# Second experts in units of whole feature rows: products feature by feature, turns on VectorE, the last expert added by one-hot products

## What was changed

The weights come in 96 units through ten slots of 1.5 MB. A unit is two whole feature rows of the gate or up matrix for each partition (feature 8p + k on partition p, 11 KB in one piece), or three or two rows of the down matrix. The products go feature row by feature row, in slices of 352 columns for gate and up, the wide ones and the narrow ones of one row in turn; the gathered tokens are laid out to match. The gate product of the next expert stands before the down product of this one. VectorE transposes the activations in 32 x 32 blocks. The last expert's rows are not written out: a matrix of its tokens' gate weights, in one-hot form, multiplies them on TensorE into the tokens' sums, while the other seven experts' rows are brought back through HBM. The first loads of these experts wait for the end of the out product. The rare general path and some semaphores of the first experts are written anew as well (not shown).

```diff
+BIG = 5
+MRING = 10
+PARTS = ((0, 3), (3, 6), (6, 9), (9, 11))
+MLOADS = [(0, "gate", s) for s in range(4)]
+for _x in range(8):
+    MLOADS += [(_x, "up", s) for s in range(4)]
+    if _x < 7:
+        _later = [(_x + 1, "gate", s) for s in range(4)]
+        _down = [(_x, "down", s) for s in range(4)]
+        MLOADS += _later if _x == 6 else _down + _later if _x == 0 else _later + _down
+MLOADS += [(_x, "down", s) for _x in (6, 7) for s in range(4)]
+MNTH = {u: n for n, u in enumerate(MLOADS)}
+MORDER = [(0, "gate"), (0, "up")]
+for _x in range(1, 7):
+    MORDER += [(_x, "gate"), (_x - 1, "down"), (_x, "up")]
+MORDER += [(7, "gate"), (7, "up"), (6, "down"), (7, "down")]
...
+        XSm = reg(25856, KT, MROWS)
+        glA = reg(31232, 704)
+        GT2 = reg(32960, N)
+        ws = WS.rearrange("p a b -> p (a b)")
+        mring = [reg(2048 + 3072 * n, 3072) if n < 6 else ws[:, 3072 * (n - 6):3072 * (n - 5)] for n in range(MRING)]
+        aTL = mring[6][:, 0:64 * FFE].rearrange("p (i s) -> p i s", i=FFE)
+        ysL = mring[7][:, 0:512]
...
-        def m_units(e):
-            g, u, dn = (a[k][0][bass.ds(e, 1)].rearrange("a b c -> (a b) c")
-                        for k in ("moe_w_gate_2", "moe_w_up_2", "moe_w_down_2"))
-            return ([proj(g, 512 * i, 512) for i in range(2)] + [proj(u, 512 * i, 512) for i in range(2)]
-                    + [proj(w, 1024, 384) for w in (g, u)] + [down(dn, k, n) for k, n in ((0, 4), (4, 4), (8, 3))])
+        def m_weights(e, kind, s):
+            w = one_expert(a[f"moe_w_{kind}_2"], e)
+            if kind == "down":
+                return w.rearrange("(p i) c -> p (i c)", i=FFE)[:, D * PARTS[s][0]:D * PARTS[s][1]]
+            return w.rearrange("(p k) c -> p (k c)", k=KT)[:, 2 * FF * s:2 * FF * (s + 1)]
...
+            def m_sweep():
+                def place(x):
+                    return sp.value_load(offs[0:1, 8 + x:9 + x], min_val=0, max_val=7) if x else 0
+                def freed(x, kind, s):
+                    if s < 3:
+                        sp.wait_ge(S("m_used"), MUSED[x, kind, s])
                     else:
+                        sp.wait_ge(S(f"m_{kind}"), x + 1)
+                for n, (x, kind, s) in enumerate(MLOADS):
+                    slot = n % MRING
+                    if n == 0:
                         sp.wait_ge(S("mm_free"), START["out1"] + 4)
+                    if n in (6, 7, 8):
+                        sp.wait_ge(S("unit_used"), max(u for u in range(cu.n) if u % 3 == n - 6) + 1)
+                    if n == MNTH[1, "gate", 0]:
+                        sp.wait_ge(S("cnt_ready"), 2)
+                    if s == 0:
+                        e = place(x)
+                    if n >= MRING:
+                        freed(*MLOADS[n - MRING])
+                    src = m_weights(e, kind, s)
+                    sp.dma_start(mring[slot][:, 0:src.shape[1]], src).then_inc(S(f"ring{slot}"), 16)
...
             def place(b, q, p, rows, G):
-                pe.wait_ge(S("G_half"), q)
+                pe.wait_ge(S("one_hot"), q)
                 cols = slice(256 * ((q - 1) % 4), 256 * ((q - 1) % 4) + 256)
                 for kk in range(2):
                     for c in range(2):
-                        at = 128 * (2 * p + kk)
-                        last = mm(b[:, 256 * kk:256 * kk + 256], rows[:, c, at:at + 128], G[:, c, cols], c == 0, c == 1)
+                        last = mm(b[:, 256 * kk:256 * kk + 256], rows[:, c, 2 * p + kk::KT], G[:, c, cols], c == 0, c == 1)
                 done(last)
...
+            def narrow(bank, xg, k, w):
+                for q in range(4):
+                    last = mm(bank[32 * q:32 * q + 32, 0:352], xg, w[:, 352 * q:352 * q + 352], k == 0, k == KT - 1)
+                return last
+            def narrow_down(bank, aT, i, w):
+                for q in range(4):
+                    last = mm(bank[32 * q:32 * q + 32, 0:256], aT, w[:, 256 * q:256 * q + 256], i == 0, i == FFE - 1)
+                return last
+            def m_sweep():
+                def loaded(u):
+                    slot, n = MNTH[u] % MRING, MNTH[u] // MRING
+                    pe.wait_ge(S(f"ring{slot}"), 16 * (PASSES[slot] + n + 1))
+                    return mring[slot]
+                def used(last, x, kind, s):
+                    last.then_inc(S("m_used" if s < 3 else f"m_{kind}"), 1)
+                def gate_or_up(x, kind):
+                    banks, xg = P[0:3] if kind == "gate" else P[3:6], XG2[:, x % 2]
+                    for s in range(4):
+                        w = loaded((x, kind, s))
+                        for k in range(2 * s, 2 * s + 2):
+                            wk_ = w[:, FF * (k % 2):FF * (k % 2) + FF]
+                            for h in range(2):
+                                for t in range(2):
+                                    c0 = 704 * t + 352 * h
+                                    last = mm(banks[h][64 * t:64 * t + 64, 0:352], xg[:, k, 0:64], wk_[:, c0:c0 + 352],
+                                              k == 0, k == KT - 1)
+                            if wide(x):
+                                last = narrow(banks[2], xg[:, k, 64:96], k, wk_)
+                        used(last, x, kind, s)
+                def down(x):
+                    aT = aTA if x < 7 else aTL
+                    for s, (i0, i1) in enumerate(PARTS):
+                        w = loaded((x, "down", s))
+                        for i in range(i0, i1):
+                            wi = w[:, D * (i - i0):D * (i - i0) + D]
+                            for t in range(2):
+                                last = mm(P[6][64 * t:64 * t + 64, :], aT[:, i, :], wi[:, 512 * t:512 * t + 512],
+                                          i == 0, i == FFE - 1)
+                            if wide(x):
+                                last = narrow_down(P[7], aTB[:, i, :], i, wi)
+                        used(last, x, "down", s)
+                for x, kind in MORDER:
+                    if kind == "gate":
+                        pe.wait_ge(S("m_xg"), x + 1)
+                        wait(pe, "m_gl", x)
+                        gate_or_up(x, kind)
+                    elif kind == "up":
+                        wait(pe, "m_act", x)
+                        gate_or_up(x, kind)
+                        if x == 0:
+                            pe.wait_ge(S("one_hot"), 3)
+                            b = job("gt1", 0)
+                            for c in range(2):
+                                last = turn(b[:, 128 * c:128 * c + 128], Gw2[:, c, :])
+                            done(last)
+                    else:
+                        pe.wait_ge(S("m_at"), x + 1)
+                        if x:
+                            pe.wait_ge(S("m_ys"), ys_done(x))
                         else:
+                            pe.wait_ge(S("mm_free"), START["gt1"] + 1)
+                        down(x)
+                pe.wait_ge(S("m_ys"), ys_done(8))
+                pe.wait_ge(S("m_act"), 8)
+                assert START["last1"] == tick.n
+                tick.n += 1
+                for c in range(2):
+                    for h in range(2):
+                        hp = slice(64 * h, 64 * h + 64)
+                        last = mm(P[2 * c + h][:, :], GT2[hp, 128 * c:128 * c + 128], ysL[hp, :])
+                done(last)
...
+            def quarters(aT, src):
+                v.transpose(aT, src.rearrange("p (r i) -> p i r", i=FFE)).then_inc(S("m_at"), 1)
+            def m_sweep():
+                dve.wait_ge(S("pool_set"), 5)
+                for c in range(2):
+                    ins = ts(Gw2[:, c, :].rearrange("p (r s) -> p r s", s=CAP64),
+                             iota2[:, 0:CAP64].unsqueeze(1).to_broadcast([128, 2, CAP64]),
+                             kw2[:, c:c + 1], kw2[:, 2 + c:3 + c], ALU.is_equal, ALU.mult)
+                    if c:
+                        mark(ins, "one_hot")
+                    else:
+                        V(ins)
+                def gate(x):
+                    wait(dve, "m_at", x)
+                    for h in range(2):
+                        dve.wait_ge(S("m_sg"), sg_done(x) + h + 1)
+                        at = slice(352 * h, 352 * h + 352)
+                        ins = tt(glA[:, at], P[h][:, 0:352], sgA[:, at])
+                    if wide(x):
+                        dve.wait_ge(S("m_sg"), sg_done(x + 1))
+                        ins = tt(glB, P[2][:, 0:352], sgB)
+                    ins.then_inc(S("m_gl"), 1)
+                def up(x):
+                    dve.wait_ge(S("m_gl"), x + 1)
+                    dve.wait_ge(S("m_up"), x + 1)
+                    for h in range(2):
+                        at = slice(352 * h, 352 * h + 352)
+                        ins = tt(glA[:, at], P[3 + h][:, 0:352], glA[:, at])
+                    if wide(x):
+                        ins = tt(glB, P[5][:, 0:352], glB)
+                    ins.then_inc(S("m_act"), 1)
+                def lay(x):
```

(286 more changed lines are left out.)

376 lines of the change are left out of this document (75 added, 301 removed).

## What the kernel has to compute

```python
D_MODEL, FFN_EXPERT, N_EXPERTS_2, TOP_K_2 = 1024, 1408, 8, 2

def _swiglu(h, wg, wu, wd):
    return (jax.nn.silu(h @ wg) * (h @ wu)) @ wd

def _moe(h, router, wg, wu, wd):
    hf = h.reshape(b * s, d)
    probs = jax.nn.softmax((hf @ router).astype(F32), axis=-1)
    top_p, top_i = lax.top_k(probs, TOP_K_2)
    top_p = top_p / jnp.sum(top_p, -1, keepdims=True)
    gates = jnp.sum(jax.nn.one_hot(top_i, N_EXPERTS_2, dtype=F32) * top_p[..., None], axis=1)
    out = jnp.zeros_like(hf)
    for e in range(N_EXPERTS_2):
        out = out + gates[:, e:e + 1] * _swiglu(hf, wg[e], wu[e], wd[e])
...
f = _moe(h, moe_router[i], moe_w_gate[i], moe_w_up[i], moe_w_down[i])
h = _layer_norm(DN_ALPHA * h + f, ln2_g[l], ln2_b[l])
```

## Baseline

| | |
|---|---|
| median of three runs | 2850.35 us |
| the profiled execution: its time, its span | 2845.78 us, 2844.1 us |
| TensorE busy | 2608.1 us (92%) |
| VectorE, ScalarE, GpSimd busy | 844.9, 541.9, 366.8 us |
| bytes read from HBM, mean rate | 705.07 MB, 253 GB/s with what is written |
| product stage of these experts, first to last matmul | 2462.9 to 2816.8 us |

### One profiled run, no edit

One profiled execution on the slowest core, in us unless ns is written; L12 is line 12 of the kernel. 1 busy time (PEld: TensorE's weight loads), 2 busy tenths in 40 slices (PEclk: granted clock), 3 DMA queues, 4 the chain that ended last, 5 costly groups with the idle time before them and its releaser, 6 DMA issues.

```text
span 2844.1 us, 37574 instructions
## 1 busy us (share of the span) xinstructions
PE 2608.1 (92%) x14946; PEld 1520.8 (53%) x14946; DVE 844.9 (30%) x1580; ACT 541.9 (19%) x1096; POOL 366.8 (13%) x478
## 2 busy tenths in 40 slices
PE   7999999998999899899898779999999999899974
PEld 4446766786333334334333258778887878533321
DVE  4666255212111111111111044641003545321102
ACT  2111122201212112112121022330002232311101
POOL 2010235100111101111111000212010021000000
PEclk9999999998999999999999799999999999899988
DMA  6434221237999999999999941235442211699996
GB/s 253 146 143 159 94 86 41 108 124 295 412 419 420 419 420 420 419 420 419 419 420 419 411 140 58 90 146 190 166 148 97 77 60 41 239 387 386 385 395 248
DMA packets 214075, 720.90 MB, mean 253 GB/s; under 512 B 13748, under 2 KB 59408, under 8 KB 164608
## 3 DMA queue, kind: packets, MB, share of 16 engines
q1 hardware_dynamic: 207472, 699.45, 63.1%
q0 software_dynamic: 6016, 18.77, 1.8%
q10 hardware_dynamic: 400, 0.15, 0.0%
HBM read 705.07 MB, written 13.24 MB: 253 GB/s over the span
## 4 chain that ended last, share of the span: by engine, by line
PE 72%; SPq 12%; DMA 7%; DVE 4%; issue 3%; ACT 2%; POOL 0%; PEldq 0%; DVEq 0%; ACTq 0%; POOLq 0%
PE P L805 70%; SPq L773 11%; DMA R<-in_w_gate_up 3%; PE P L808 2%; DVE R L1817 2%; DMA WS<-in_w_mod 1%; DMA WS<-in_w_down 1%; DMA R<-in_w_down 1%; ACT R L2663 1%; DMA WS<-in_w_gate_up 1%; DVE R L1823 1%; SPq L738 1%; SPq L757 0%; DMA WS<-in_moe_w_up 0%; ACT L2663 0%
## 5 line engine op out<-in xcount | busy, mean ns | idle before, releaser
L805 PE MATMUL P<-R 128*32 128x256 f32 (+10 forms) x6972 | 1044.7, 448 | 87.3 <-DMA R<-in_w_down 24.9
L805 PEld LDWEIGHTS P<-R 128*32 128x32 f32 (+4 forms) x6972 | 494.0, 147 | 571.4 <-issue 427.6
L805 PE MATMUL P<-WS,R 128*64 128x512 f32 (+6 forms) x2772 | 536.0, 532 | 43.6 <-DMA WS<-in_w_down 14.3
L2663 ACT ACTIVATE R<-P 128x512 f32<-128x512 f32 (+6 forms) x428 | 211.6, 496 | 1755.9 <-PE P L805 1373.4
L805 PE MATMUL P<-R,WS 128*128 128x256 f32 (+1 forms) x1888 | 507.2, 427 | 7.2 <-ACT R L2663 3.0
L805 PEld LDWEIGHTS P<-R,WS 128*128 128x128 f32 x1888 | 357.8, 192 | 140.4 <-issue 94.5
L805 PE MATMUL P<-xT,WS 128*128 128x256 f32 (+2 forms) x1728 | 400.6, 385 | 9.3 <-ACT xT L2663 3.5
L805 PEld LDWEIGHTS P<-WS,R 128*64 128x64 f32 (+2 forms) x2772 | 187.0, 135 | 318.8 <-issue 259.1
L805 PEld LDWEIGHTS P<-xT,WS 128*128 128x128 f32 (+2 forms) x1728 | 317.9, 188 | 70.9 <-issue 20.7
L1817 DVE TENSOR_TENSOR R<-P,R 128x512 f32<-128x512 f32 (+3 forms) x160 | 97.3, 608 | 480.5 <-PE P L805 345.5
L3215 POOL PARTITION_BROADCAST R<-R x180 | 121.0, 672 | 702.3 <-DMA R<-in_b_gate_up 339.6
(11 more groups left out here) (208 smaller groups left out, 829.7 us busy)
## 6 DMA issues: line engine op xcount, KB each, us to landing
R<-in_w_gate_up SPq DMA_DIRECT2D x167, 1024.0 KB, 26.5
WS<-in_w_gate_up SPq DMA_DIRECT2D x89, 1024.0 KB, 26.6
R<-in_w_down SPq DMA_DIRECT2D x85, 1024.0 KB, 26.6
WS<-in_w_in SPq DMA_DIRECT2D x60, 1024.0 KB, 7.4
WS<-in_w_down SPq DMA_DIRECT2D x43, 1024.0 KB, 26.6
WS<-in_w_mod SPq DMA_DIRECT2D x24, 1024.0 KB, 8.0
R<-in_moe_w_down SPq DMA_DIRECT2D x23, 1024.0 KB, 12.0
WS<-in_moe_w_gate SPq DMA_DIRECT2D x20, 1024.0 KB, 11.2
```

The costliest lines, as they stand in the source:

```text
L805: return nc.tensor.matmul(out, lhsT, rhs, start=start, stop=stop, skip_group_check=True)
L2663: return nc.scalar.activation(out, in_, f, **kw)
```

## Measured

The kernel now needs 0.72% less time.

The changed kernel takes 2832.52 us (median of four runs, 2827.09 to 2833.14) against 2850.72 us before: 0.9928 of it, with a 95% interval of 0.9907 to 0.9948. That is 18 us faster, where 42 us were forecast. The profiled executions span 2844.1 us before and 2825.3 us after, both near the low end of their runs.

| us in the profiled execution | before | after | fewer switches, loads in order |
|---|---|---|---|
| start of the experts' products | 2462.88 | 2454.69 | 2458.44 |
| from there to the end of their last product | 353.9 | 349.7 | 323.6 |
| from there to the end | 27.3 | 21.0 | 20.9 |
| span | 2844.1 | 2825.3 | 2803.0 |

What follows compares the result with a forecast made beforehand. TensorE was taken to bound the five wide experts and loads the narrow ones; 36 us less in the products and 6 us less behind them gave 42 us less, hence 2808 us, between 2790 and 2834.

Steps and rivals of the forecast that it cites:

- the price of a wide expert: Products of each of five wide experts: 45 us estimated, against 46.1 us before; five take 225 us, to 2688.
- the way to a slower kernel: Short weights loads and tile switches, 10 us more per wide expert; strided gathering 10 us: about 2865 us, slower chance 0.04.
- the stage: Experts' products, from the start at 2463: they end near 2780 instead of 2816.8, 36 us less.
- Long rows: Weight loads of the last experts: units with long rows should move at about 420 GB/s.
- set the end: Narrow experts after 2688: products need 30 us each, so loads bound them; 37.5 MB missing take 89 us.
- the ring: Weight slots at the end of the wide experts: hold 14.4 MB of what the last three experts need.
- Strided reading of the gathered rows: Strided gathering, a risk in the slower case: 10 us more.
- The tail: Behind the last product: about 8 us plus 3 us for saturated queues, instead of 17.3; 6 us less; layer norm's 10 stay.

Runs made afterwards that it cites:

- fewer switches, loads in order: Changed kernel with second expert's gate loaded before first one's down product, and narrow products per unit in turning order, 12 switches a wide expert: 2804.67 us, 0.9847.

## Afterwards

### Why the forecast of 42 us missed, with 18 us measured

**The step that failed is the price of a wide expert.** The forecast took 45 us for the products of a wide expert (one with narrow rows too) after the change, allowing hardly more for "more switches between wide and narrow tiles"; measured are 50.6 us, against 46.1 us with its transposes before the change. The cause is the new order, which changes between 64-column and 32-column tiles twice in each of 27 feature rows, 54 times an expert. With the same matmuls and loads, but all wide products of a loaded unit ahead of its narrow ones (24 switches), a wide expert took 46.2 us and the kernel 2812.05 us; with 12 switches and the loads in the order of use, 44.8 us and 2804.67 us. The load order alone moved nothing (2833.21 us). So the switches at 0.12 to 0.145 us each cost the changed kernel most of what was missing. The forecast named switches and short weight loads as the way to a slower kernel, at 10 us an expert; above the 45 us it was 5.6 us, five times, and of the two it was the switches, as the weight loads stayed the same. (That case was put at 2865 us; its 50 and 10 us on top of 2808 come to 2868.)

The weight loads of the kernel after show where a switch loses time, here from the wide part of a feature row to its narrow part:
```profile
2524.00 0.20 PEld L774 LDWEIGHTS P<-WS,R 128*64 128x64 f32 x4 [0.57 <-issue]
2524.35 0.14 PEld L774 LDWEIGHTS P<-WS,R 128*64 128x64 f32 x2 [0.15 <-issue]
2524.65 0.14 PEld L774 LDWEIGHTS P<-WS,R 128*64 128x64 f32 x2 [0.15 <-issue]
2525.34 0.16 PEld L774 LDWEIGHTS P<-WS,R 128*32 128x32 f32 x8 [0.54 <-issue]
```
Loads of one tile size follow each other at 0.30 us, one product ahead of their use. The first load of the other size comes 0.69 us after the last one: it did not run ahead, but began only 0.39 us after the last wide matmul had started, where matmuls of one size start 0.29 us apart.

The Trainium skill, page TensorEngine Tiling (Array Packing), section Key Properties, says: "Changing tiling mode (not just tile) drains the TensorE". The three runs and these loads agree with it. The products without narrow rows change only between two tiles of one size, and gate and up also between two banks. There the time of a record goes with its columns, 0.148 us for 352 and 0.215 us for 512 from start to start, so changes of that kind show no such price.

**The rest of the stage came near the forecast, in part by luck.** Long rows were to load at about 420 GB/s: they did, at 423 to 425 where free to run. The loads were to set the end, some 89 us behind the wide experts: they lead the chain of waits from 2757 us, and the last product of all ends at 2804.3 us, 88 us after the last wide one at about 2716.5 us. But that match hides two differences. One gate of a narrow expert (9.7 us) stands ahead of the last wide product, and the ring, by the DMA records, then held about 11 MB and not 14.4. Counted from the wide experts' own 253 us, the rest took 97 us, where the forecast had 92 (2688 to 2780 us). Strided reading of the gathered rows, 10 us in the way to a slower kernel, cost 1.1 us (16.95 to 18.08 us). In all the stage took 349.7 us where 317 were forecast (2463 to 2780 us): 28 of the 33 us are the wide experts, 5 times 5.6, and 5 the rest. So it fell by 4.2 us instead of 36.

**The tail was right in size.** Eight us and three more, for the other experts' rows, were forecast in place of 17.3, 6 us less; it fell by 6.4 us. Writing and fetching the seventh expert's rows through busy queues takes 6.5 and 5.8 us, and it holds the additions up until 4.3 us after the one-hot products, where 3 us were allowed.

**Eight us came from ahead of these experts, and the forecast had none of them.** TensorE skips the general path of the first experts, and the rewrite made that program a third as long: 6.20 us of its sequencer became 0.38 us. With the long body put back, 6.18 us returned there, and the kernel took 2837.1 us, 4.6 more, though the intervals overlap. Of the 6.18 us 3.7 us were left at the next step of the chain. So some 4 to 5 of the eight us are put down to the shorter program. The other 3 to 4 us are not explained; they lie within what kernels with the same front show, whose products start at 2454.7 to 2461.0 us, the earliest being the changed kernel in its profiled execution.

The DMA rows have a 16 KB packet of instructions inside each of the two long stops and none inside the short one. The Trainium skill, page Runtime: NRT & Kernel Launch, section Instruction fetch mechanics, says that a taken branch beyond the pages in hand stalls until its target is fetched. A longer skip that costs 6 us fits that, though the rows do not name the engine that the packet is for, and it takes only 1.1 of the 6 us.

So the 18.8 us between the two profiled executions are 8 of the front, 4 of the stage and 6 of the tail, where the forecast had 0, 36 and 6; the stage's large gain was paid back in tile switches, and that the front came to the forecast's help was luck.

### What to carry to other kernels

Count the changes of tile size, not only columns and matmuls: an order that follows the data row by row can pay a switch for every row, while doing all products of one size in a loaded unit first costs nothing and keeps the ring as it is. When one engine releases the slots of a ring at its own pace, filling the ring earlier gains nothing by itself; look for what slows the release. And read what a program skips, not only what it runs: a branch over a long unrolled body stands in the chain of waits.

### What the runs showed of the hardware that was not expected

A change between 64-column and 32-column tiles cost 0.12 to 0.145 us in float32 products of 256 to 512 columns at the full granted clock. A skipped TensorE program three times as long held its sequencer for 6.18 us instead of 0.38 us. Loads with rows of 8 to 12 KB moved 423 to 425 GB/s. Those of the kernel before moved 385 to 390 GB/s at a full DMA share; a third of their bytes, the down matrices, had rows of 4 KB, the others 2 or 1.5 KB. An estimate from the bytes and times of single packets: in the kernel before (2520 to 2680 us) sixteen engines would move 352 GB/s in pieces of 1.5 KB, 368 in pieces of 2 KB and 393 in pieces of 4 KB; in the kernel after (2720 to 2800 us) it is 418 with 8 KB and 422 with 11 or 12 KB.
